# Starting three SBUF regions of a two-block transformer kernel at multiples of 1024 bytes

## The diff under test

A helper allocates a filler up to the next multiple of 1024 bytes. It is called ahead of X (H follows X, which is 8192 bytes long) and ahead of the arena. The program's instructions stay the same; their addresses in these regions move, X and H by 192 bytes, the arena by 832.

```diff
+        def align():
+
+            n = -nc.sbuf_base % 1024
+            if n:
+                sb(f"gap{nc.sbuf_base}", [P, n // 4])
+
+        align()
         X = sb("X", [P, KD, L])
         h_at = nc.sbuf_base
         H = sb("H", [P, KD, L])
...
         ARENA = 23460
+        align()
         arena_at = nc.sbuf_base
         arena = sb("arena", [P, ARENA])
```

## The program it belongs to

```python
D_MODEL, SEQ, D_FF = 1024, 256, 2816

def swiglu(h, w_gate, w_up, w_down):
    return (jax.nn.silu(h @ w_gate) * (h @ w_up)) @ w_down

def conv_ffn(h, w_up, w_dw, b_dw, w_down):
    a, v = jnp.split(h @ w_up, 2, axis=-1)
    return (jax.nn.silu(causal_dwconv(a, w_dw, b_dw)) * v) @ w_down

# first block, layers 0 and 1: x += swiglu; x += mamba2 (layer 0) or moba attention (layer 1); x += swiglu
# second block, layers 0 and 1: x += conformer_conv (0) or nsa_attention (1); x += conv_ffn
```

## Where the time went without the edit

| what | before |
|---|---|
| median time, 3 runs | 2075.44 us |
| the profiled execution's own time | 2077.19 us |
| its span in the profile | 2075.4 us |
| TensorE (PE) busy | 1911.9 us, 92% |
| VectorE (DVE) busy | 1254.2 us, 60% |
| ScalarE (ACT) busy | 763.4 us, 37% |
| mean granted TensorE clock | 0.953 of full speed |
| TensorE's share of the chain that ended last | 83% |

### Its profile

How to read it: one execution, slowest core, us unless ns; L and a number is a source line. 1 busy time by engine, 2 the same in 40 slices (tenths; PEclk the granted TensorE clock), 3 DMA queues, 4 the chain that set the end, 5 groups by cost and what they waited for, 6 DMA issues and landing times.

```text
span 2075.4 us, 34471 instructions
## 1 busy us (share of the span) xinstructions
PE 1911.9 (92%) x13735; PEld 1792.8 (86%) x13740; DVE 1254.2 (60%) x1924; ACT 763.4 (37%) x1114; POOL 125.5 (6%) x176
## 2 busy tenths in 40 slices
PE   2999999989999999998999998837999999699999
PEld 2999888867899999998879998736999989579998
DVE  6566655674466666758645444894766613547665
ACT  3344311031333354435444434323444411354442
POOL 0000000100000000000110000540000000130000
PEclk9999999999999999999999998967999999699999
DMA  9677644911377747766624553311455424114552
GB/s 394 230 285 269 236 160 144 377 46 61 132 259 277 263 145 284 269 249 226 246 82 167 188 187 126 122 41 61 162 183 182 162 102 145 39 43 152 188 185 81
DMA packets 51051, 370.96 MB, mean 179 GB/s; under 512 B 5664, under 2 KB 5664, under 8 KB 6048
## 3 DMA queue, kind: packets, MB, share of 16 engines
q1 hardware_dynamic: 41760, 302.81, 40.4%
q0 software_dynamic: 9216, 67.11, 8.3%
HBM read 368.86 MB, written 1.05 MB: 178 GB/s over the span
## 4 chain that ended last, share of the span: by engine, by line
PE 83%; DVE 11%; ACT 3%; issue 1%; DMA 1%; POOL 0%; DVEq 0%; SPq 0%; ACTq 0%; POOLq 0%
PE up L486 12%; PE up L485 12%; PE up L487 12%; PE up L478 11%; PE acc L487 6%; PE acc L486 6%; PE acc L485 6%; DVE arena L1629 4%; PE acc L543 3%; PE up L746 3%; PE acc L654 2%; DMA mring<-in_mods 1%; DVE w_lo L1242 1%; PE stat L457 1%; PE stat L463 1%
## 5 line engine op out<-in xcount | busy, mean ns | idle before, releaser
L1242 DVE TENSOR_TENSOR w_lo<-ring,w_hi 128x2048 fp32r<-128x2048 f32 x198 | 453.5, 2291 | 266.0 <-ACT w_hi L984 265.9
L485 PE MATMUL up<-H_hi,w_hi 128*128 128x256 f32 x2112 | 595.8, 282 | 9.2 <-DVE w_lo L1242 9.0
L486 PE MATMUL up<-H_lo,w_hi 128*128 128x256 f32 x2112 | 597.6, 283 | 0.0
L487 PE MATMUL up<-H_hi,w_lo 128*128 128x256 f32 x2112 | 593.2, 281 | 0.0
L984 ACT ACTIVATE w_hi<-ring 128x2048 fp32r<-128x2048 f32 x198 | 377.9, 1909 | 232.6 <-PE acc L487 123.0
L485 PEld LDWEIGHTS up<-H_hi,w_hi 128*128 128x128 f32 x2112 | 400.2, 190 | 14.5 <-DVE w_lo L1242 9.9
L487 PEld LDWEIGHTS up<-H_hi,w_lo 128*128 128x128 f32 x2112 | 401.2, 190 | 0.0
L486 PEld LDWEIGHTS up<-H_lo,w_hi 128*128 128x128 f32 x2112 | 399.2, 189 | 0.0
L478 PE MATMUL up<-H,ring 128*128 128x256 f32 x1280 | 287.8, 388 | 15.8 <-DVE arena L1604 14.5
L486 PE MATMUL acc<-hid_lo,w_hi 128*128 128x256 f32 x1056 | 298.8, 283 | 0.0
L487 PE MATMUL acc<-hid_hi,w_lo 128*128 128x256 f32 x1056 | 298.8, 283 | 0.0
(11 more groups left out here) (245 smaller groups left out, 2116.0 us busy)
## 6 DMA issues: line engine op xcount, KB each, us to landing
ring<-in_weights SPq DMA_DIRECT2D x276, 1024.0 KB, 4.8
mring<-in_mods POOLq DMA_DIRECT2D x64, 1024.0 KB, 7.6
mring<-in_mods SPq DMA_DIRECT2D x8, 1024.0 KB, 10.1
con<-in_constants SPq DMA_DIRECT2D x1, 1408.0 KB, 16.3
X<-in_x SPq DMA_DIRECT2D x1, 1024.0 KB, 13.4
out<-X SPq DMA_DIRECT2D x1, 1024.0 KB, 3.9
cact<-in_c SPq DMA_DIRECT2D x1, 512.0 KB, 3.4
vec<-in_vectors SPq DMA_DIRECT2D x1, 467.0 KB, 4.1
```

Of the source, the lines that this page charges most:

```text
L485: mm(dst, hi, x_hi, start=start, stop=False, skip_group_check=True)
L486: mm(dst, hi, x_lo, start=False, stop=False, skip_group_check=True)
L487: return mm(dst, lo, x_hi, start=False, stop=stop, skip_group_check=True)
L1242: dve.tensor_tensor(w_lo[s % 3][:, :], ring[:, n % RING, :], w_hi[s % 3][:, :].bitcast(F32), ALU.subtract).then_inc(split_ready, 1)
```

## Forecast, written ahead of the run

The prediction took TensorE, busy for 92% of the span, to bound the kernel. Its likeliest case summed to 0 us, giving 2075 us, range 2050 to 2081 us.

## On the chip

Change in run time: +0.73%.

The changed kernel takes 2091.27 us (median of 6 runs, 2088.94 to 2092.67) against 2075.7 us for the kernel before (6 runs): a ratio of 1.0073, with a 95% interval of 1.006 to 1.0086. That is slower by 15.6 us, outside the range of 2050 to 2081.

A forecast was written before the change was run, and what follows sets the result against it.

The forecast's parts named there:

- That TensorE bounds the kernel where the change acts: Whole kernel: TensorE is busy for 92% of the span; the feed-forward layers hold 9,504 of its 13,735 matmuls.
- that instructions stay the same: Whole kernel: the change removes no instruction and adds none.
- a row crossing a multiple of 1024 costs nothing: Moving rows of 1024 bytes: all cross a boundary before, none afterwards; three observations were given against any cost.
- the sum of the likeliest case is therefore 0 us: Whole kernel: no crossing cost to save and VectorE's split off the chain's end, so a change of 0 us.
- the strongest way to slower: SBUF: moving rows, stationary slices and splits' streams meet more often; 1 ns per fp32r matmul, 9.5 us, 2085 us; slower 0.13.
- Mean durations of 282, 283 and 283 ns: Moving rows from H_hi, H_lo and hid: they cross at different places yet take alike, which spoke against a cost.
- The average of 118.5 ns over three slots: Feed-forward layers: ScalarE starts a split every 17.07 us per three weight slots, 144 matmuls, so one takes 118.5 ns.
- the fp32 rows show nothing over two passes: fp32 matmuls from H: their rows cross too, yet take two passes of 106.5 ns, about 213 ns, and nothing over.
- The 128-column matmuls that start 0.06 us apart: Matmuls from tri_r: 512-byte rows without a crossing are as much over, in proportion, as 256-column ones at 0.11 to 0.12 us.
- all 12 ns over half an fp32 matmul might come back: Rival for faster, fp32r matmuls: rows pay at the crossing; all back 114 us, 1961 us, a fifth 2052 us; faster 0.30.
- The count of 94 fp32 matmuls in 20 us: fp32 matmuls of 256 columns: 94 in 20.00 us, so about 213 ns each, two passes of 106.5 ns.

## Afterwards

### Why the prediction was wrong

The main cause: the change put the normalized input's low part (H_lo) in step with the split weights. In step means a multiple of 512 bytes apart, the length of one stationary slice; the moving rows are the activations, the stationary slices the weights. With every moving row in step with the stationary slices, the fp32r matmuls of gate and up start 120.0 ns apart; with H_lo 640 bytes (modulo 1024) past the weights they had started 117.8 ns apart. There are 6,336 of them, and 6,336 x 2.2 ns = 13.9 us of the 15.6 us lost. Shifting all regions of the changed kernel by 192 bytes, so that nothing was aligned but all was in step, kept the loss (2089.87 us); shifting all of the kernel before by 832 bytes, so that the arena was aligned but out of step with H, had none (2075.59 us); moving only the split weights of the changed kernel by 192 bytes undid it and more (2068.48 us).

Point by point:

- That TensorE bounds the kernel where the change acts, and that instructions stay the same, held: TensorE's busy time grew by 16.8 us, the span by 15.5 us.
- That a row crossing a multiple of 1024 costs nothing held: in the changed kernel no moving row crosses one, and the matmuls were not faster. With everything moved 192 bytes on, every row crossed again, and the spacing was the same 120.0 ns.
- The step that failed is "the sum of the likeliest case is therefore 0 us". It asked only what each row's own address costs. It put the distance between two operands of one matmul at nothing, without a reason, and named it only as the strongest way to slower, at 1 ns for each of 9,504 matmuls, 2085 us, which the range of 2050 to 2081 us left out. Of the streams named there, the moving rows against the stationary slices are the ones that the runs bear out, and the term was mis-sized. It measured 2.2 ns, on the 6,336 matmuls that had been out of step. The other 3,168, the down-projection, had been in step all along and lost nothing.
- The row that would have said so was read too coarsely. Mean durations of 282, 283 and 283 ns for rows from H_hi, H_lo and the hidden tiles were taken to show that the place makes no difference. H_hi and the hidden tiles cross at the same place, as both begin on multiples of 1024 within the arena, so only H_lo differed. The starts, taken over whole slots, show 117.8 ns where H_lo was out of step and 120.0 ns where all operands lay in one region, in the trace of the kernel before alone. The average of 118.5 ns over three slots hid the two.
- Two of the reasons for 0 us could not have shown a cost. That the fp32 rows show nothing over two passes goes in a circle, as the pass was taken to be half of their own time, and no run shows that they are two passes. The 128-column matmuls that start 0.06 us apart were read in steps of 0.01 us, too coarse for a few ns.
- The hope that all 12 ns over half an fp32 matmul might come back had the wrong cause and a wrong size. The count of 94 fp32 matmuls in 20 us, from which 213 ns each were taken, includes those already under way at its start; 419 in a row took 90.60 us in the kernel before, 215.8 ns from start to start. Half of that is 108 ns, so the excess was 10.6 ns, some 100 us in all and not 114 us. Out of step, whether for one moving part in three or for all, the spacing only fell to 117.7 to 117.9 ns. What the remaining 10 ns are was not tried.

The Trainium skill, "TensorE: Matmul & The Clock Gate", section "Step-by-step: what each phase is for", tells of two independent SBUF read ports of TensorE, one for the streaming operand and one for the weight load. "SBUF — State Buffer" of the Trainium skill, section "SBUF: two separate sides", adds that TensorE never waits for anyone. By these rules the change should have had no effect. The measurements differ and decide: with the weights alone moved by 192 bytes the spacing went from 120.0 to 117.7 ns. That it is the two reads which hinder each other, and where they would meet, was not seen; the runs show only that the distance matters.

### What to carry to other kernels

Where matmuls run back to back in fp32r, what is worth trying is the distance of the moving from the stationary tiles in SBUF, not their alignment: tidy tables of power-of-two offsets put every stream in step, which is the slow case here. A shift of the weights' tiles by 192 bytes was worth 22.8 us of 2091 us. The distance has to be measured, as not every shift helps: 160 bytes did not, as the next section shows. To find such a cost in a trace, divide the time between two far-apart starts by the number of matmuls, kind by kind, as mean durations and averages over mixed kinds hide 2 ns.

### What the runs showed of the hardware that was not expected

In the feed-forward layers the fp32r matmuls lost about 2% at a clock of 1.00 (120.0 against 117.8 ns) when all moving rows lay a multiple of 512 bytes from the stationary slices. Moving rows that lay 640 or 832 bytes past the slices, modulo 1024, were free of it (the weights moved on by 192 bytes are the case of 832). One moving part in three out of step was enough for the whole effect, and all three gave no more. A cost that each matmul pays for its own two operands would have left two thirds of it, so how the loss arises stays open.

Nor is every distance outside the multiples of 512 free. One attention layer splits its projection weights in the same way. There the weights begin at float 9000 of the arena, 160 bytes past a multiple of 512, while the high part of the input (H_hi_moba) begins on one. Its first 384 matmuls stream from H; these are the starts of two of them, 288 matmuls apart, in the kernel before:

```profile
965.31 0.28 PE L746 MATMUL up<-H_hi_moba,w_hi_moba 128*128 128x256 f32 x1
...
999.44 0.28 PE L746 MATMUL up<-w_hi_moba,H_hi_moba 128*128 128x256 f32 x1
```

and after:

```profile
973.03 0.28 PE L756 MATMUL up<-H_hi_moba,w_hi_moba 128*128 128x256 f32 x1
...
1007.59 0.28 PE L756 MATMUL up<-w_hi_moba,H_hi_moba 128*128 128x256 f32 x1
```

That is 34.13 / 288 = 118.5 ns before and 34.56 / 288 = 120.0 ns after, although after the change every moving row there stands 160 bytes off the slices; only H_lo against H_hi_moba came into step. Whether 160 bytes is itself a slow distance, or whether the moving rows must not be in step with each other either, no run separates. Which other distances are free, and down to what step, was not measured.

The fp32 matmuls from the ring, whose moving rows in H moved by 192 bytes while the ring stayed, showed nothing: 388 ns each in both kernels, and over one long stretch the same pace, before:

```profile
309.68 90.60 PE L478 MATMUL up<-H,ring 128*128 128x256 f32 x419
```

and after:

```profile
309.77 90.60 PE L488 MATMUL up<-H,ring 128*128 128x256 f32 x419
```
